# Feature-major frames, norm weights and output, and a first stage fed in quarters

## The edit

The host hands in the frames as 128 partitions x 8 tiles x 384 frames, and all norm weights as one array of 128 x 77; it turns the output `y`, of the same form as the frames, back to rows. The frames are loaded straight into `X`, a quarter at a time, each quarter followed by the quarters of chunk 0 of the gate and up weights that meet it; then come the quarters of chunk 1. ScalarE and VectorE split quarter by quarter, and TensorE runs `pe_start`, which goes through the features once and serves gate and up together, after 12 matmuls of ones on ones. Chunks 0 and 1 use other banks, so that chunk 2 need not wait for them to be taken. The squares are summed by ScalarE and VectorE later, and the norm's sum is made within chunk 2. At the end no tile is transposed: the root is formed on one column per token tile, spread over the partitions by three matmuls with ones, applied by VectorE to 8 tiles, and each tile is stored on its own.

```diff
--- before.py
+++ after.py
...
-        def norm_sums_pool(pool, s, base=0):
+        def norm_sums_pool(pool, s, base=0, tiles=KD):
             pool.wait_ge(sem(f"x_ready{s}"), base + 1)
             pool.tensor_tensor(acc[:, :], X[:, 0, :], X[:, 0, :], ALU.mult).then_inc(sem("acc"), 1)
-            with pool.Fori(1, KD) as m:
+            with pool.Fori(1, tiles) as m:
...
@@ -198,79 +196,80 @@
             act.activation(rsb[:, columns], var[:, columns], ACT.Sqrt).then_inc(sem("rs"), 1)
-        X_HALF = KD // 2
...
+        PAIRS_X = KD // 2
+        def wide(W, s, p):
+            return W[:, s, :].rearrange("p (w k n) -> p w k n", w=2, k=PAIRS_X)[:, :, p, :]
         def start_sp(sp, ffn):
-            ffn.load_gate(sp, 0, 0)
+            for c in (0, 1):
+                cols = slice(c * P, (c + 1) * P)
+                for p in range(PAIRS_X):
+                    if c == 0:
+                        sp.dma_start(X[:, 2 * p:2 * p + 2, :], a["x"][:, 2 * p:2 * p + 2, :]).then_inc(sem(f"x_in{p}"), 16)
+                    for part, w in enumerate((ffn.wg, ffn.wu)):
+                        at = (part * KD + 2 * p) * P
+                        dst = RAW[:, c, at:at + 2 * P].rearrange("p (k n) -> p k n", k=2)
+                        landed = raw_in[c] if p == PAIRS_X - 1 else sem(f"piece_in{c}{p}")
+                        sp.dma_start(dst, w[:, 2 * p:2 * p + 2, cols]).then_inc(landed, 16)
             sp.dma_start(ident[:, :], a["c_ident"]).then_inc(sem("ident_in"), 16)
-            sp.dma_start(grow0[:, :], gain_rows(*GAINS[0])).then_inc(sem("gain0_in"), 16)
...
         def start_pe(pe):
-            pe.wait_ge(sem("ident_in"), 16)
-            pe.wait_ge(sem("gain0_in"), 16)
-            pe.transpose(misc_ps[:, 0:KD], grow0[:, :], ident[0:KD, 0:KD]).then_inc(sem("gain_turned"), 1)
+            pe.wait_ge(sem("ones_set"), 1)
+            for _ in range(12):
+                pe.matmul(misc_ps[:, 0:P], ones[:, :], ones[:, :], start=True, stop=True)
+        def piece_hi(act, c, p):
+            act.wait_ge(raw_in[c] if p == PAIRS_X - 1 else sem(f"piece_in{c}{p}"), 32)
+            act.activation(wide(WH, c, p), wide(RAW, c, p), ACT.Copy)\
+                .then_inc(hi_done if p == PAIRS_X - 1 else sem("piece_hi"), 1)
+        def piece_lo(dve, c, p):
+            if p == PAIRS_X - 1:
+                dve.wait_ge(hi_done, c + 1)
+            else:
+                dve.wait_ge(sem("piece_hi"), (PAIRS_X - 1) * c + p + 1)
+            dve.tensor_tensor(wide(WL, c, p), wide(RAW, c, p), wide(WH, c, p).bitcast(F32), ALU.subtract)\
+               .then_inc(lo_done if p == PAIRS_X - 1 else sem("piece_lo"), 1)
+        def start_act(act):
+            act.dma_start(gains[:, :], a["gains"]).then_inc(sem("gains_in"), 16)
+            for p in range(PAIRS_X):
+                piece_hi(act, 0, p)
+                if p == 0:
+                    act.wait_ge(sem("gains_in"), 16)
+                act.wait_ge(sem(f"x_in{p}"), 16)
+                for k in (2 * p, 2 * p + 1):
+                    act.activation(XH[:, k, :], X[:, k, :], ACT.Copy, scale=gain(k)).then_inc(sem("xh"), 1)
+            for p in range(PAIRS_X):
+                piece_hi(act, 1, p)
             for k in range(KD):
-                if k % X_HALF == 0:
...
+                if k == KD // 2:
+                    split_hi(act, 2, 0, 1, SLOT)
+                act.activation(Y[:, k, :] if k else acc[:, :], X[:, k, :], ACT.Square).then_inc(sem("sq" if k else "acc"), 1)
+            split_hi(act, 3, 1, 1, SLOT)
             norm_root_act(act, 0)
         def start_pool(pool):
             pool.memset(ones[:, :], 1.0).then_inc(sem("ones_set"), 1)
+            pool.memset(root_y[:, 3:4], EPS).then_inc(sem("eps_set"), 1)
+        def start_dve(dve):
+            for p in range(PAIRS_X):
+                piece_lo(dve, 0, p)
+                for k in (2 * p, 2 * p + 1):
+                    norm_tile_dve(dve, 0, k, gain(k))
+            for p in range(PAIRS_X):
+                piece_lo(dve, 1, p)
             for k in range(1, KD):
-                pool.wait_ge(sem("sq"), k)
...
+                if k == KD // 2:
+                    split_lo(dve, 2, 0, SLOT)
+                dve.wait_ge(sem("sq"), k)
+                dve.wait_ge(sem("acc"), k)
+                dve.tensor_tensor(acc[:, :], acc[:, :], Y[:, k, :], ALU.add).then_inc(sem("acc"), 1)
             norm_root_dve(dve, 0)
+            split_lo(dve, 3, 1, SLOT)
@@ -279,7 +278,8 @@
             def __init__(self, f, li, which, s, c0, next_widths, xh=XH, xl=XL, banks_free=0):
                 self.xh, self.xl, self.banks_free = xh, xl, banks_free
                 self.f, self.s, self.c0, self.c1 = f, s, c0, c0 + KF
-                self.last = s + 1 == N_NORMS - 1
+                self.first, self.last = c0 == 0, s + 1 == N_NORMS - 1
+                self.first_banks = ((down_ps[0], down_ps[1]), (gate_ps[1], up_ps[1])) if self.first else tuple(zip(gate_ps, up_ps))
                 self.wg = a[f"w_ffn{which}_gate"][li].rearrange("(k p) n -> p k n", p=P)
                 self.wu = a[f"w_ffn{which}_up"][li].rearrange("(k p) n -> p k n", p=P)
                 self.wd = a[f"w_ffn{which}_down"][li].rearrange("(k p) n -> p k n", p=P)
@@ -299,7 +299,7 @@
                                                                   ((KD * P, 2 * KD * P), self.wu[:, :, cols])])
             def sp(self, sp):
-                first = 1 if self.c0 == 0 or self.last else 0
+                first = 1 if self.first or self.last else 0
                 with sp.Fori(first, KF // 2) as i:
                     self.load_gate(sp, i, 0)
                     self.load_gate(sp, i, 1)
@@ -312,13 +312,32 @@
                              [((0, HALF // 2 * P), self.wd[:, k0:k1, cols]),
                               ((HALF // 2 * P, HALF * P), self.wd[:, k1:k0 + HALF, cols])])
+            def pe_start(self, pe):
+                for j, banks in enumerate(self.first_banks):
+                    for k in range(KD):
+                        if k == KD - 2:
+                            pe.wait_ge(lo_done, j + 1)
+                        elif k % 2 == 0:
+                            pe.wait_ge(sem("piece_lo"), (PAIRS_X - 1) * j + k // 2 + 1)
+                        at = [(part * KD + k) * P for part in (0, 1)]
+                        for n, (W, x, made) in enumerate(((WH, XH, "xh"), (WL, XH, "xh"), (WH, XL, "xl"))):
+                            if j == 0 and n != 1:
+                                pe.wait_ge(sem(made), k + 1)
+                            for part, ps in enumerate(banks):
+                                mm = pe.matmul(ps[:, 0:T], W[:, j, at[part]:at[part] + P], x[:, k, :],
+                                               start=(k == 0 and n == 0), stop=(k == KD - 1 and n == 2))
+                                if k == KD - 1 and n == 2:
+                                    mm.then_inc(multiplied if part else self.gate_done, 1)
             def pe(self, pe):
                 def gate_pair(i, first):
+                    unused = self.first and isinstance(i, int)
                     for j in (0, 1):
                         s = (self.c0 + j) % 2
                         pe.wait_ge(lo_done, self.c0 + j + 2 * i + 1)
                         for part, ps in ((0, gate_ps[j]), (1, up_ps[j])):
-                            if not first:
+                            if not first and not (unused and j == 0):
                                 pe.wait_ge(self.act_done if part else self.scaled, 2 * i + (self.n0 + j - 1))
@@ -336,14 +355,20 @@
                                     mm = pe.matmul(ps[:, 0:T], w(WH, k), self.xl[:, k, :], start=False, stop=(k == KD - 1))
                             else:
                                 for k in range(KD):
+                                    if unused and j == 0 and part == 0 and k == 2:
+                                        norm_sum_pe(pe, self.s)
                                     mm = product(pe, ps[:, 0:T], w, k, self.xh[:, k, :], self.xl[:, k, :], k == 0, k == KD - 1)
                             mm.then_inc(multiplied if part else self.gate_done, 1)
                             if first and j == 0 and part == 0:
                                 norm_sum_pe(pe, self.s)
                 if self.banks_free:
                     pe.wait_ge(sem(f"x_ready{self.s}"), self.banks_free)
-                gate_pair(0, True)
-                with pe.Fori(1, KF // 2) as i:
+                if self.first:
+                    self.pe_start(pe)
+                    gate_pair(1, False)
+                else:
+                    gate_pair(0, True)
+                with pe.Fori(2 if self.first else 1, KF // 2) as i:
                     gate_pair(i, False)
                 def down_pair(i, first):
@@ -363,8 +388,6 @@
                                 mm = product(pe, down_ps[mm_][:, 0:T], w, k, AH[:, kk, :], AL[:, kk, :],
                                              kk == 0, kk == KF - 1)
```

(131 more changed lines are left out.)

9 lines of the change are left out of this document (removed).

## The computation

```python
def rmsnorm(x, g):
    return x * lax.rsqrt(jnp.mean(x * x, axis=-1, keepdims=True) + EPS) * g

def ffn_half(x, g, wg, wu, wd):          # wg, wu: 1024 x 2816, wd: 2816 x 1024
    h = rmsnorm(x, g)
    return x + 0.5 * ((jax.nn.silu(h @ wg) * (h @ wu)) @ wd)

for i in range(2):                       # all in float32
    x = ffn_half(x, norm_ffn1[i], ...)   # i = 0: the first thing that runs
    x = x + mixer_i(rmsnorm(x, norm_mix[i]))   # latent attention, then retention
    x = ffn_half(x, norm_ffn2[i], ...)   # i = 1: the last before the final norm
y = rmsnorm(x, norm_final)               # returned with the new caches and states
```

## Baseline

| | before |
|---|---|
| time, median of 3 runs | 1673.13 us (1671.84 to 1673.36) |
| profiled execution: its own time | 1672.17 us |
| profiled execution: span of the trace | 1670.4 us |
| TensorE matmuls, share of the span | 98% |
| TensorE, share of the chain that ended last | 95% |
| VectorE / ScalarE / GpSimd, share of the span | 49% / 39% / 17% |
| DMA, mean over the span | 138 GB/s |

### Its profile

How to read it: one execution, slowest core, us unless ns; L and a number is a source line. 1 busy time by engine, 2 the same in 40 slices (tenths; PEclk the granted TensorE clock), 3 DMA queues, 4 the chain that set the end, 5 groups by cost and what they waited for, 6 DMA issues and landing times.

```text
span 1670.4 us, 25098 instructions
## 1 busy us (share of the span) xinstructions
PE 1640.2 (98%) x9513; PEld 1582.4 (95%) x9513; DVE 820.3 (49%) x969; ACT 652.9 (39%) x815; POOL 277.6 (17%) x247
## 2 busy tenths in 40 slices
PE   7999999989999999999999999999999999999997
PEld 6999999978899999999999999898989899999997
DVE  6444444754364444445444344574746576444332
ACT  5444323365344443224444323333333355444232
POOL 2111112440021111121111122202020202111021
PEclk9999999999999999999999999999999999999998
DMA  5444344461044444345444344647474754444342
GB/s 166 126 126 126 107 132 135 137 184 46 19 110 135 122 122 115 108 131 138 126 126 126 111 122 139 229 169 253 166 254 164 258 183 133 126 127 126 108 121 85
DMA packets 341737, 231.19 MB, mean 138 GB/s; under 512 B 8429, under 2 KB 312634, under 8 KB 341690
## 3 DMA queue, kind: packets, MB, share of 16 engines
q1 hardware_dynamic: 341690, 230.55, 45.9%
HBM read 209.57 MB, written 20.94 MB: 138 GB/s over the span
## 4 chain that ended last, share of the span: by engine, by line
PE 95%; DVE 2%; POOL 1%; ACT 1%; issue 1%; DMA 0%; DVEq 0%; SPq 0%; POOLq 0%; ACTq 0%
PE bank L142 27%; PE bank L144 27%; PE bank L143 27%; PE bank L1417 1%; PE bank L1419 1%; PE bank L1418 1%; PE bank L877 1%; PE bank L1484 1%; PE bank L1454 1%; PE bank L1525 1%; POOL qp L1211 1%; PE bank L853 1%; PE bank L857 1%; DVE WL L136 1%; PE bank L1443 0%
## 5 line engine op out<-in xcount | busy, mean ns | idle before, releaser
L129 ACT ACTIVATE WH<-RAW 128x2048 fp32r<-128x2048 f32 (+2 forms) x199 | 336.9, 1695 | 589.9 <-PE bank L144 557.2
L136 DVE TENSOR_TENSOR WL<-RAW,WH 128x2048 fp32r<-128x2048 f32 (+2 forms) x199 | 407.7, 2050 | 297.2 <-ACT WH L129 296.8
L142 PE MATMUL bank<-XH,WH 128*128 128x384 f32 x1400 | 470.8, 336 | 0.0
L144 PE MATMUL bank<-XH,WL 128*128 128x384 f32 x1400 | 467.8, 334 | 0.0
L143 PE MATMUL bank<-XL,WH 128*128 128x384 f32 x1400 | 467.7, 334 | 0.0
L142 PEld LDWEIGHTS bank<-XH,WH 128*128 128x128 f32 x1400 | 262.8, 188 | 3.9 <-issue 1.8
L143 PEld LDWEIGHTS bank<-XL,WH 128*128 128x128 f32 x1400 | 262.8, 188 | 1.0
L144 PEld LDWEIGHTS bank<-XH,WL 128*128 128x128 f32 x1400 | 262.8, 188 | 0.0
L142 PE MATMUL bank<-AH,WH 128*128 128x384 f32 x704 | 238.3, 339 | 0.0
L143 PE MATMUL bank<-AL,WH 128*128 128x384 f32 x704 | 237.8, 338 | 0.0
L144 PE MATMUL bank<-AH,WL 128*128 128x384 f32 x704 | 237.8, 338 | 0.0
(11 more groups left out here) (249 smaller groups left out, 1799.2 us busy)
## 6 DMA issues: line engine op xcount, KB each, us to landing
RAW<-w_ffn_gate_dram SPq DMA_DIRECT2D x88, 512.0 KB, 4.0
RAW<-w_ffn_up_dram SPq DMA_DIRECT2D x88, 512.0 KB, 5.2
RAW<-w_ffn_down_dram SPq DMA_DIRECT2D x64, 384.0 KB, 4.0
RAW<-w_ret_in_dram SPq DMA_DIRECT2D x48, 512.0 KB, 4.8
RAW<-w_ffn_down_dram SPq DMA_DIRECT2D x64, 320.0 KB, 3.3
st<-state_ret_dram SPq DMA_DIRECT2D x32, 512.0 KB, 7.0
new_state_sample_dram<-st SPq DMA_DIRECT2D x32, 512.0 KB, 6.6
RAW<-w_ret_out_dram SPq DMA_DIRECT2D x16, 512.0 KB, 4.0
```

The costliest lines, as they stand in the source:

```text
L129: ins = act.activation(dst(WH), src, ACT.Copy)
L136: ins = dve.tensor_tensor(dst(WL), src, dst(WH).bitcast(F32), ALU.subtract)
L142: pe.matmul(ps, wh, xh, start=first, stop=False)
L144: return pe.matmul(ps, wl, xh, start=False, stop=last)
```

## Expected

TensorE was taken to bound the kernel; start 11.5 us plus transposes 2.4 us less tail 0.4 us gave 13.5 us, shaded to 13 us: 1660 us predicted, range 1656.5 to 1664.5 us.

## Measured

The kernel now needs 0.83% less time.

The changed kernel takes 1658.05 us (median of 4 runs, 1657.47 to 1659.42) where the kernel before takes 1672.49 us (median of 4 runs): a ratio of 0.9917, with a 95% interval of 0.9902 to 0.9932, 14.4 us less. The forecast of 1660.0 us with its range of 1656.5 to 1664.5 us holds the time. The profiled execution took 1657.47 us, with a span of 1655.2 us, 15.2 us less than the span before.

What follows compares the result with a forecast made beforehand.

Steps and rivals of the forecast that it cites:

- The forecast sum for it: Start of the kernel: a lost start of 6 us instead of 20, about 13 us off, less 1.5 us for stalls: 11.5 us gained.
- the end of chunk 0: Start: chunk 0 of gate and up expected to end near 14.5 us, with VectorE about 1.9 us per quarter, TensorE 2.1 us.
- The first quarter: Start: a quarter of the frames and of chunk 0, 0.66 MB, lands near 4.5 us, the others about 2 us apart.
- What is given back at the start: Behind the reciprocal: chunk 3's split, the scaling of two banks and chunk 4's split come in a row, 1.5 us of stalls.
- the late split of chunk 4: Start: chunk 4's split comes last in the row behind the reciprocal, within the 1.5 us of stalls; also named for the 1675 us case.
- six transposes: End: six transposes between down products go, about 0.4 us each, 2.4 us gained.
- a longer tail: After the last X tile: new tail of 11.7 us against 11.3 us before, no gain, 0.4 us lost.
- Nothing in the middle changes: Between start and end: the steady stream of matmuls stays as it was, so no time is gained or lost there.
- unseen waits: Whole kernel: the summed gain of 13.5 us is shaded to 13 us for waits that can't be seen.

## Afterwards

### Why the prediction held, and where its steps were off

- **The main cause is the start.** The forecast sum for it was 11.5 us; with the new start alone, the old end and the old addresses, the kernel took 1662.43 us instead of 1672.48 us, 10.05 us less. The mechanism was right: the frames no longer pass through transposes and copies, quarters let TensorE begin at 6.40 us, and by 23.9 us it has done 96 matmuls of chunks 0 and 1 where the kernel before had done 24 and the norm's sum. The term that was mis-sized is the end of chunk 0, put at 14.5 us and measured at 15.6 us. The first quarter landed at 5.0 us instead of 4.5, and the second 2.8 us behind it instead of 2, so TensorE waited once more. Some 0.4 us more went in rounding: the forecast's own figures (19.8 us lost before, 6.2 us after, 1 us for the norm's sum) give 12.6 us ahead of the stalls, not 13.
- **What is given back at the start**, in stalls behind the first two chunks, was put at 1.5 us. In the trace of the changed kernel the gaps are 2.23 us (24.80 to 27.03, of which the norm's sum itself starts at 25.90) and 0.86 us (42.76 to 43.62). Less the 0.17 us of a usual distance and the roughly 1.1 us that the sum takes, that is 0.9 + 0.7 = 1.6 us. The size was right, the place only in part: the late split of chunk 4 was named, the wait of the norm's sum for the adds of the squares was not. That the size fits is in part luck.
- **The quarters carry 4.2 us of the gain**: with chunks 0 and 1 loaded and split whole the changed kernel took 1662.29 us. TensorE then waited until 10.75 us for its first product, and ran the first eight at a granted clock of 0.50, 1.2 GHz, after 4.26 us without work; with quarters the first product follows 0.20 us behind the matmuls of ones, and the products run at 1.00, 2.4 GHz. The forecast's sum had no term for the clock. The Trainium skill, TensorE: Matmul & The Clock Gate, Part 1, says that the clock is gated down when the array has been idle and released by activity; the trace agrees, with 0.50 behind the idle stretch and 1.00 again behind eight products. Matmuls of ones that ended 4.26 us ahead of the first product no longer kept the clock up; what they are worth with the quarters behind them, no run shows. The other 5.8 us or so of the start (transposes and copies gone, other banks) are not told apart either.
- **The end** was forecast as 2.4 us for six transposes less 0.4 us for a longer tail, 2.0 us. Between a kernel with the new start and the old end and one with both new, it is 1.64 us by the times. Their traces show both terms a little off: the last down projection is 2.0 us shorter without the transposes, and the tail 0.6 us longer at the same clock (11.3 us with its matmuls at a granted clock of 1.00, against 10.7). That the tail is 11.3 us in the profiles of the kernels before and after is chance: before, its last sums ran at 0.50 and took 1.44 us instead of 0.83.
- **"Nothing in the middle changes" was wrong.** The new four-column tensor moved the tiles that the feed-forward stages read by 32 bytes of each partition, and the matmuls of the second feed-forward stage went from 176.0 to 173.3 ns each. With the columns put elsewhere and all else as changed, the kernel took 1660.79 us instead of 1658.05: 2.7 us of the gain are this. The tensors alone, unused in the kernel before, gave 4.1 us. By the starts of the matmuls 1584 of them gain 2.7 ns each, 4.3 us, and the three other down projections lose 0.65 ns on 1584 matmuls, 1.0 us: 3.3 us, between the two measurements. (With the tensors alone the last of the three ran at 175.4 ns and gained 0.3 us instead, which makes 3.9 us there.)
- It was neither clock nor transfers: the granted clock is 1.00 and the DMA share 0.45 and 0.46 in the slow and in the fast stage, and a weight load takes 188 ns in both. The Trainium skill, SBUF — State Buffer, says in its table of terms that DMA uses other ports of the memory than the engines; the equal shares fit that, without testing it.

So the kernel gained 14.4 us where 13 were forecast, through errors that partly cancel: start and end were put 1.8 us too high (13.5 us summed against 10.05 + 1.64), and against that stand 0.5 us taken off for unseen waits and 2.7 us from a place that was left out. The rest of the way from 1660 to 1658.05 us is the kernel before, whose median was 1673.13 us at the forecast and 1672.49 us in the comparison. That the time lies so near the forecast is in part luck; without the gain in the middle it would have been 1660.8 us. The three measured steps, 10.05, 1.64 and 2.74 us, lead from one kernel to the next, so they add up to 14.4 us by construction.

What stays open: why 32 bytes matter, and why the down projection's tiles at their shifted address ran at 173.3 ns in the second stage and at 176.7 ns in the three others. Unshifted they ran at 176.0 ns in every stage. Only shifts of 32 bytes and of 1536 bytes (which changed no pitch) were tried, alone or together.

### What to carry to other kernels

When TensorE is busy to the end, a late first product costs most of its delay (here 4.3 us of waiting and 1.2 us of a lower clock became 4.2 us): send the first weights and the first inputs in pieces that meet each other, so that the split and the products begin with the first piece, and keep TensorE busy until they arrive. Look for the squares and sums that a later stage waits for: they queue behind splits on the same engine. And when a change adds or drops a tensor, compare the distance of matmul starts stage by stage in stages that it did not touch; a change of addresses alone gave 4.1 us here, more than the new end did, and a run with unused tensors tells them apart.

### What the runs showed of the hardware

- Matmuls on 128x384 operands started every 173.3 ns or every 176.0 to 176.7 ns, mostly for a whole stage. 32 bytes more for the operand that streams, and for no other of that stage's gate and up part, took its 1056 matmuls from 176.0 to 173.3 ns. The durations (least, median, most) tell it too: 336/336/337 ns against 336/337/343. The address is not all: the down projection's tiles, moved by 32 bytes, ran at 173.3 ns in one stage and at 176.7 ns in three, and in one run the pace changed within a stage.
- After 4.26 us without work TensorE's granted clock was 0.50 for 2.7 us of products, and pairs of matmuls started 0.64 us apart instead of 0.35; idle stretches of 0.4 and 0.8 us left it at 1.00.
- At the start of the trace the granted clock read 1.00 while the matmuls ran at the lower level: the first eight products of the kernel before started 0.32 us apart and the later ones 0.173 us. The distance of starts is the safer sign there.
- The same tail came at two clocks: six matmuls of one column took 0.83 us at a granted clock of 1.00 and 1.44 us at 0.50, six of 128 columns 0.94 and 1.65 us.
